# Attention stage of a hybrid block: the PE order of weighted values, scores, transposes and fill is regrouped

### What does this kernel compute?

```python
def diff_attention(q, k, v, ...):          # 4 heads, 2 maps of 64 dims, values of 128 dims
    q, k = rms_norm(q), rms_norm(k)
    mask = key_chunk[None, :] <= q_chunk[:, None]          # block-causal, chunks of 64
    s = einsum('bhmqd,bhmkd->bhmqk', q_blk, k) * scale
    p = softmax(where(mask, s, -inf))
    p = p[:, :, 0] - lam * p[:, :, 1]
    o = einsum('bhqk,bhkd->bhqd', p, v)
    return rms_norm(o, out_gain) * (1.0 - lambda_init)
```

### What does the change do?

Only the table `C_STEPS` is changed. The number of fill steps of each tile stays the same. Before, the order on PE was: scores of tile s+1, 2 or 3 fill steps, transposes of tile s, 4 to 9 fill steps, weighted values of tile s, 0 to 16 fill steps. After it is: scores of s+1, transposes of s, all of the tile's fill steps in one run, weighted values of s, and directly behind them scores of s+2 and transposes of s+1. In heads 0 to 2 at t = 4, 3, 2 and 1, and in the last head at t = 2, 4 to 8 fill steps are kept behind the weighted values, since preparations for the next head stand three fill steps behind them.

```diff
         C_KT, C_KBACK, C_OUT = 776, (794, 799), 806
         C_QT, C_S_FIRST, C_V_FIRST, C_FIRST = 3, 7, (10, 15), 26
 
-        C_STEPS = ({7: (2, 9, 11), 6: (2, 9, 11), 5: (2, 9, 11), 4: (2, 8, 13), 3: (2, 8, 14), 2: (3, 8, 12), 1: (3, 8, 11), 0: (3, 8, 16)},
-                   {7: (2, 9, 10), 6: (2, 9, 8), 5: (2, 9, 7), 4: (2, 8, 7), 3: (2, 7, 6), 2: (2, 6, 5), 1: (2, 5, 4), 0: (3, 4, 0)})
+        C_STEPS = ({7: (0, 22, 0), 6: (0, 22, 0), 5: (0, 22, 0), 4: (0, 17, 6), 3: (0, 17, 7), 2: (0, 15, 8), 1: (0, 16, 6), 0: (0, 27, 0)},
+                   {7: (0, 21, 0), 6: (0, 19, 0), 5: (0, 18, 0), 4: (0, 17, 0), 3: (0, 15, 0), 2: (0, 9, 4), 1: (0, 11, 0), 0: (0, 7, 0)})
```

### What did one profiled run look like?

How to read it: one execution, slowest core, us unless ns; L and a number is a source line. 1 busy time by engine, 2 the same in 40 slices (tenths; PEclk the granted TensorE clock), 3 DMA queues, 4 the chain that set the end, 5 groups by cost and what they waited for, 6 DMA issues and landing times.

```text
span 942.8 us, 15129 instructions
## 1 busy us (share of the span) xinstructions
PE 928.7 (99%) x5283; PEld 767.1 (81%) x5283; DVE 604.1 (64%) x1406; ACT 368.0 (39%) x782; POOL 292.6 (31%) x225
## 2 busy tenths in 40 slices
PE   7999999999999999999999999999999999999998
PEld 6788888888788888888887888888888878888887
DVE  6777677647565667656726465566466567555995
ACT  5422333343333333432334554465455562122341
POOL 4222233453222222222125133232132123233652
PEclk9999999999999999999999999999999999999999
DMA  6112112212211121221101111111101113334503
GB/s 230 34 46 54 44 44 46 54 48 57 67 57 35 56 67 36 67 54 38 57 23 35 34 24 34 34 24 34 34 25 34 48 32 112 112 112 167 222 1 133
DMA packets 73000, 58.12 MB, mean 62 GB/s; under 512 B 4114, under 2 KB 62700, under 8 KB 72940
## 3 DMA queue, kind: packets, MB, share of 16 engines
q1 hardware_dynamic: 70700, 55.23, 19.9%
q10 hardware_dynamic: 2240, 2.12, 0.9%
HBM read 48.93 MB, written 8.40 MB: 61 GB/s over the span
## 4 chain that ended last, share of the span: by engine, by line
PE 94%; DVE 2%; ACT 1%; POOL 1%; issue 1%; DMA 1%; SPq 0%; ACTq 0%; POOLq 0%
PE PS L1336 22%; PE PS L1334 22%; PE PS L1338 22%; PE PS L1651 3%; PE PS L1676 3%; PE PS L1794 3%; PE PS L1796 3%; PE PS L1795 3%; PE PS L1669 2%; PE PS L1480 1%; PE PS L1508 1%; PE PS L1479 1%; PE PS L1501 1%; PE PS L1407 1%; PE PS L1522 1%; PE PS L1528 1%
## 5 line engine op out<-in xcount | busy, mean ns | idle before, releaser
L1336 PE MATMUL PS<-h_lo,w_hi 128*128 128x512 f32 x784 | 314.8, 402 | 0.0
L1334 PE MATMUL PS<-h_hi,w_hi 128*128 128x512 f32 x784 | 312.2, 398 | 2.6 <-POOL w_lo L714 1.6
L1338 PE MATMUL PS<-h_hi,w_lo 128*128 128x512 f32 x784 | 313.7, 400 | 0.0
L714 POOL TENSOR_TENSOR w_lo<-w_raw,w_hi 128x512 fp32r<-128x512 f32 x100 | 147.5, 1475 | 441.5 <-ACT w_hi L867 440.5
L1334 PEld LDWEIGHTS PS<-h_hi,w_hi 128*128 128x128 f32 x784 | 147.5, 188 | 33.9 <-issue 2.4
L1336 PEld LDWEIGHTS PS<-h_lo,w_hi 128*128 128x128 f32 x784 | 147.5, 188 | 28.1 <-issue 0.7
L1338 PEld LDWEIGHTS PS<-h_hi,w_lo 128*128 128x128 f32 x784 | 147.7, 188 | 27.2 <-issue 0.8
L867 ACT ACTIVATE w_hi<-w_raw 128x512 fp32r<-128x512 f32 x100 | 62.7, 627 | 47.6 <-PE PS L1338 43.7
L2201 DVE TENSOR_REDUCE mx<-PS 128x1 f32<-128x1024 f32 (+7 forms) x64 | 48.4, 756 | 49.7 <-PE PS L1656 49.7
L1917 DVE SCALAR_TENSOR_TENSOR acc<-pre,cw,acc 128x1024 f32<-128x1024 f32 x36 | 56.2, 1562 | 1.3
L1135 ACT ACTIVATE prob<-PS,nm,r_qk 128x1024 f32<-128x1024 f32 (+7 forms) x64 | 52.6, 829 | 5.5 <-DVE nm L2205 5.3
(11 more groups left out here) (288 smaller groups left out, 1561.4 us busy)
## 6 DMA issues: line engine op xcount, KB each, us to landing
w_raw<-in_w_in SPq DMA_DIRECT2D x98, 256.0 KB, 2.8
x_in<-in_x SPq DMA_DIRECT2D x8, 512.0 KB, 7.8
zv<-gate_dram SPq DMA_DIRECT2D x8, 512.0 KB, 3.4
out_sb<-in_x SPq DMA_DIRECT2D x4, 1024.0 KB, 12.7
out<-out_sb SPq DMA_DIRECT2D x16, 256.0 KB, 2.2
gate_dram<-gate_st SPq DMA_DIRECT2D x7, 512.0 KB, 2.9
grow<-g_dram ACTq DMA_DIRECT2D x8, 256.0 KB, 3.2
w_raw<-in_w_up_gdn SPq DMA_DIRECT2D x8, 256.0 KB, 2.9
```

What stands on the lines that cost most here:

```text
L714: pool.tensor_tensor(lo[:, b, :], w_raw[:, b, :], hi[:, b, :].bitcast(F32), ALU.subtract)\
L1334: pe.matmul(dst, w, hi, start=first, stop=False)
L1336: pe.matmul(dst, w, lo, start=False, stop=False)
L1338: mm = pe.matmul(dst, lo_w, hi, start=False, stop=last)
```

### How fast was the old version?

| quantity | before |
|---|---|
| time, median of 3 runs | 944.63 us (944.55 to 944.96) |
| profiled execution, its time | 944.84 us |
| profiled execution, its span | 942.8 us |
| PE busy | 928.7 us, 99% of the span |
| weight loads (PEld) busy | 767.1 us, 81% |
| DVE busy | 604.1 us, 64% |
| ACT busy | 368.0 us, 39% |
| POOL busy | 292.6 us, 31% |
| PE on the chain that ended last | 94% |
| granted TensorE clock | 1.000 of full speed |

### What happened to the run time?

The edit hardly moved the run time (+0.31%).

The changed kernel takes 947.74 us as the median (946.86 to 948.05), against 944.63 us before: a ratio of 1.0031 with a 95% interval of 1.0022 to 1.0039. It is slower by 3.1 us. Its profiled execution took 947.74 us, with a span of 945.9 us.

The account below looks back on a forecast made before the run. The prediction took PE to bound the attention stage: 3.2 + 1.0 = 4.2 us saved by fewer returns to fill, less 1.2 us of new waits, gives 3.0 us gained. It forecast 941.6 us, range 939.6 to 944.4 us.

Parts of the forecast that it names:

- PE bounds the stage and hardly waits: Attention stage: PE is busy 99% of the span and hardly ever waits, so only its own stream moves the end.
- Each return to fill costs 0.08 to 0.11 us: PE's tiles: fewer returns to fill save about 0.17 us in some 19 merged tiles, 0.08 in 12 or 13: 4.2 us.
- The entries inside the cluster: Values to scores, scores to transposes on PE: not free; with the transposes' lost weight-load cover, 0.02 to 0.1 us allowed.
- New waits, 1.2 us in all: PE's new waits where heads end and in the last head's short runs: 1.2 us allowed in all.
- the forecast gain of 3.0 us: Whole kernel: 4.2 us saved less 1.2 us of new waits, 3.0 us gained.
- The norm at the heads' ends: DVE's 5.6 us between last values and next maxima: the next transposes just about meet their combined probabilities.
- The last head: End of the last head: runs are short, transposes wait for the previous values' taking-out; within the 1.2 us allowed.
- The other side: ACT takes fill out only behind exponentials; PE catches up, losing 0.2 us per tile: 948 us; slower overall given 0.11.

### Why was the prediction wrong?

The main cause of the measured loss: the change moved PE's work, and in two spots what PE needs next now stands behind other work in the order of its engine. On ACT the taking-out of a finished half of a fill tile stands behind two exponentials; on DVE, in the last head, the next maxima stand behind the rounding of y, the other branch's result. Together these two spots cost more than the merging gave. With only ACT's taking-out moved ahead of the exponentials at two tiles, the kernel took 945.51 us instead of 947.74 us; with only DVE's rest of y moved behind the maxima, 944.29 us; with both, 942.15 us, below the 944.63 us of before. Not all of the y work's cost is the change's: the same move in the kernel before gained 1.6 us there (943.25 against 944.86 us), so about 1.8 of its 3.4 us are. With ACT's 2.2 us that makes about 4.0 us lost, against about 1 us that the merging gained, net of the waits left in it.

The points of the prediction, one by one:

- **PE bounds the stage and hardly waits, so only PE's own stream moves the end.** True of the kernel before (1.4 us of PE waiting in the stage) and the step that misled. It does not hold for a change that moves when PE asks for things: PE waited 5.5 us after. ACT and DVE had slack by their busy shares (39% and 64%), but the order of their programs decided.
- **Each return to fill costs 0.08 to 0.11 us; about 0.17 us per merged tile, 4.2 us in all.** The mechanism was right and the size was too large. A fully merged tile gained 0.10 us (8.86 to 8.76 us). In the kernel with ACT's taking-out mended, the scores gained 1.95 us against the kernel before over 28 tiles (from +0.23 us at tile 2 to -1.72 us at tile 30), 0.07 us per tile. The entries inside the cluster cost more than the 0.02 to 0.1 us left for them. The seven transposes of one tile up to the next fill went from 0.68 us to 0.74 us, and their first weights are no longer loaded under a fill matmul: that load began 0.23 us ahead of the first transpose before (594.16 and 594.39 us) and begins with it after (593.85 us). From the weighted values to the next scores takes 0.17 us more than to a fill matmul (601.33 - 599.68 = 1.65 us against 598.71 - 597.23 = 1.48 us), where the old entry from fill into the scores cost 0.32 - 0.23 = 0.09 us.
- **New waits, 1.2 us in all, at the heads' ends from DVE's output norm and in the last head.** This is the step that failed. The waits that the change made come to some 4 us (5.5 us listed after, 1.4 us before). By the starts of the scores the stage lost 4.3 us in waits where 1.2 us was allowed, and gained 1.8 us elsewhere where 4.2 us was forecast; so the forecast gain of 3.0 us became a loss. The norm at the heads' ends, which was forecast, cost nothing seen: in the changed kernel the combined probabilities behind the third head's norm are ready 1.2 us ahead of their transposes (730.87 against 732.03 us), and with the taking-out mended, the transposes that come next behind the second head's norm start without a wait. The last head was named, but as a wait for the taking-out of the values, which is only 0.7 us of it, and too small: with its old table back and heads 0 to 2 new, the kernel took 945.31 us, so the last head lost 2.4 us. About 1.8 us of that is the y work between scores and maxima. The rest is put down to the run of 11 steps ahead of the last tile's transposes, which is too short for the softmax chain: 0.73 us of wait is left there with both edits. That is a reading of the trace, since no run took this wait away by itself.
- **The other side: ACT takes out the fill only behind the exponentials and PE catches up, 0.2 us per tile, 948 us.** The mechanism was there, but not in every tile. PE lost 1.3 and 0.5 us at two of the 32, where the half of a fill tile ends 3 or 2 steps behind the transposes and PE needs its bank, the memory that this half fills, twelve steps on; before, the taking-out at the first of the two stood ahead of the exponentials (645.96 us against 646.61 us). That the total of 948 us came true is an accident: the last head gave the greater part, 2.4 of 3.1 us.

That the bank waits though ACT is idle is the order of ACT's program. With the taking-out moved ahead of the exponentials, it began 0.51 us behind the start of the step that completes the bank (645.31 against 644.80 us); in the changed kernel that step starts at 645.05 us and ACT's idle time ends at 646.04 us, so for about half a microsecond ACT stood idle beside a bank that was ready. The Trainium skill, "TensorE: Matmul & The Clock Gate", section "Architectural detail: the array is 16× 32×32, not 1× 128×128", says that the queues of ScalarE and VectorE are strictly first in, first out. The trace agrees: the bank that was complete with the step at 645.05 us was taken out at 648.52 us, behind both exponentials.

The entry into the scores, which went from 0.09 to 0.17 us, is the larger part of the 0.14 us that a merged tile gives back. The Trainium skill, "TensorEngine Tiling (Array Packing)", section "Key Properties", says that a change of the tiling mode drains TensorE. The trace is in line with that for the scores, which use the array in halves of 64 rows: they start 0.32 us behind the last fill matmul, where a fill matmul starts 0.23 us behind. But no run here shows that the drain is the cause, since fill behind the transposes, with no such change, starts 0.08 us late too.

### What carries over to other kernels?

When the order of the bounding engine is changed, list for each other engine what stands ahead of its next answer in its own program, and at which step the bounding engine needs that answer; busy shares don't tell it. Side work that ran under a filler is not free once the filler moves: put it behind the next link of the latency chain, as the rest of y behind the maxima, which gained 1.6 us even in the old order. And measure a regrouping with such waits mended before it is judged: here it lost 3.1 us with them and, against the old order with the same y edit, gained about 1 us without (0.8 to 0.9 us by the two traces, while the intervals of the times overlap).

### What was not expected of the hardware?

Merging kinds of matmul on PE saved little, since the entries inside the merged cluster cost nearly as much as the returns to fill that went. Behind the weighted values the scores cost 0.17 us, behind fill 0.09 us; fill behind scores costs 0.11 us, behind transposes or weighted values 0.08 us; the entries from fill into transposes or weighted values show no cost (0.23 and 0.24 us, the pace of fill). Merging three clusters into one saved two returns (0.19 us) and gave back about 0.14 us: 0.08 us at the scores and 0.06 us in the transposes. A part of the net gain is the pace of the long run itself: from 594.90 to 599.44 us twenty fill steps took 0.227 us each, while the nine from 599.02 to 601.09 us in the kernel before took 0.230 us each, which is 0.07 us in 22 steps. What makes the pace of the longer run better wasn't tried. The three parts come to 0.12 us, beside the 0.10 us that the tile gained.
